# A hybrid encoder block in fp32 parts: the q/k norm's column sums taken by two fp32r products instead of one fp32 product

## The edit

The squares are now split too: ScalarE squares into `sq`, copies the rounded high part to `sqh`, GpSimd subtracts for the low part `sql`, and `qk_norm` is two fp32r products with a block matrix of ones in fp32r, `ones_r`, which VectorE makes once. `sqh` lies where `a2` of the LRU was, so the first copy waits for `om_ready`. GpSimd issues the stores of group j-3 behind the low part of group j. In ScalarE's order the square of the new group now comes first, then the root of the group before, and last the high part of group j-2, which came first before. The count of tiles of the first expert is raised to two where it is smaller (one more VectorE operation on one column in the router), with one more tile allowed in the lists. With these inputs the first expert has two tiles or more already: the kernel before relies on it, as its loop finds the first expert's weights in place at tile 1.

```diff
-    MAX_TILES = NE + (2 * T - NE) // P
-    LIST = MAX_TILES + 1
+    MAX_TILES = NE + 1 + (2 * T - NE) // P
+    LIST = MAX_TILES
...
+    sqh = at("sqh", A1 + 2 * XW, [P, 2, HALF], F32R)
+    sql = at("sql", A3, [P, 2, HALF], F32R)
...
+    ones_r = const("ones_r", [P, P], F32R)
...
-    ltok = const("ltok", [P, 32])
+    ltok = const("ltok", [P, 40])
...
# GpSimd
+            step(nc.gpsimd.memset(ltok[:, 32:40], 0.0))
...
-            for j in range(4 * NM):
-                store_qk(j)
+            def square_low(j):
+                pool.wait_ge(qk_sq_high, j + 1)
+                nc.gpsimd.tensor_tensor(sql[:, j % 2, :], sq[:, j % 2, :], sqh[:, j % 2, :].bitcast(F32),
+                                        ALU.subtract).then_inc(qk_sq_low, 1)
+
+            for j in range(4 * NM + 3):
+                if j < 4 * NM:
+                    square_low(j)
+                if j >= 3:
+                    store_qk(j - 3)
...
# ScalarE
                         g = 4 * NM + j
-                        if j >= 2:
-                            qk_high(j - 2)
                         if j < 4 * NM:
                             act.wait_ge(group_done, g + 1)
                             if j >= 2:
                                 act.wait_ge(qk_mm, j - 1)
                             A(sq[:, j % 2, :], ps[:, g % 4, :], ACT.Square).then_inc(qk_sq, 1)
+                            act.wait_ge(qk_sq, j + 1)
+                            if j == 0:
+                                act.wait_ge(om_ready, NM - 1)
+                            A(sqh[:, j % 2, :], sq[:, j % 2, :], ACT.Copy).then_inc(qk_sq_high, 1)
                         if j >= 4 * NM - 2 and j < 4 * NM:
                             unit_high(j + 4)
                         if 1 <= j <= 4 * NM:
...
                             A(rt[:, jj % 2, :], ps[:, 4 + jj % 2, :], ACT.Sqrt, scale=1.0 / HD, bias=eps[:, 0:1]).then_inc(qk_rms, 1)
+                        if j >= 2:
+                            qk_high(j - 2)
...
# VectorE, behind the splits of the normed input
+            dve.wait_ge(consts_built, 1)
+            V.tensor_copy(ones_r[:], ones_blk[:]).then_inc(ones_rounded, 1)
...
             step(V.tensor_reduce(out=ntile[:], in_=tfull[:], axis=AX.X, op=ALU.add))
+            step(V.tensor_scalar(ntile[:, 0:1], ntile[:, 0:1], 2.0, None, ALU.max))
...
# TensorE
             def qk_norm(j):
-                pe.wait_ge(qk_sq, j + 1)
+                pe.wait_ge(qk_sq_low, j + 1)
                 if j >= 2:
                     pe.wait_ge(qk_rms, j - 1)
-                mm_(ps[:, 4 + j % 2, :], ones_blk[:], sq[:, j % 2, :], start=True, stop=True).then_inc(qk_mm, 1)
+                mm_(ps[:, 4 + j % 2, :], ones_r[:], sqh[:, j % 2, :], start=True, stop=False)
+                mm_(ps[:, 4 + j % 2, :], ones_r[:], sql[:, j % 2, :], start=False, stop=True).then_inc(qk_mm, 1)
...
+            pe.wait_ge(ones_rounded, 1)
```

More of the change, by code:

```diff
@@ L291, in build_block @@
         qk_sq = sem("qk_sq")
+        qk_sq_high = sem("qk_sq_high")
+        qk_sq_low = sem("qk_sq_low")
+        ones_rounded = sem("ones_rounded")
         qk_mm = sem("qk_mm")
@@ L1290, in _ @@
                                    op1=ALU.add).then_inc(first_index, 1)
-            V.scalar_tensor_tensor(out=ltok[:], in0=ps[:, 4, 0:32], scalar=-1.0, in1=lemp[:], op0=ALU.add,
+            V.scalar_tensor_tensor(out=ltok[:, 0:32], in0=ps[:, 4, 0:32], scalar=-1.0, in1=lemp[:], op0=ALU.add,
                                    op1=ALU.add).then_inc(lists_ready, 1)
```

## What the kernel has to compute

```python
def rms_norm(x, g):
    y = x * lax.rsqrt(jnp.mean(x * x, axis=-1, keepdims=True) + EPS)
    return y * g

hn = rms_norm(h, norm1_g)
x_lru, g_lru, q, k, v = jnp.split(hn @ w_in, splits, axis=-1)        # each 512 wide
y_lru = rms_norm(rg_lru(conv(x_lru), ...) * gelu(g_lru), lru_out_g)
q = rms_norm(q.reshape(B, S, 4, 2, 64), q_norm_g)                    # mean over 64
k = rms_norm(k.reshape(B, S, 4, 2, 64), k_norm_g)
o = rms_norm(diff_attention(q, k, v, lam, slopes), sub_norm_g)
h = h + concat([y_lru, o]) @ w_out
h = h + hier_moe(rms_norm(h, norm2_g), ...)   # y += gate * (silu(x @ w_g[e]) * (x @ w_u[e])) @ w_d[e]
```

## The kernel as it stood

| | before |
|---|---|
| time, median of 3 runs | 983.15 us |
| the profiled execution: own time / span | 981.41 us / 979.4 us |
| PE, DVE, ACT, POOL busy in the span | 95%, 64%, 54%, 12% |
| mean granted TensorE clock | 0.984 of full speed |
| L1396 matmuls, 128x512, mean of one (pipelined, so that one starts before the one ahead of it has ended) | 0.40 us |
| L1064 reciprocal 128x512, mean of 16 | 3351 ns |
| L1068 scaling, L1042 low part, 128x512, mean of 16 | 751 ns, 683 ns |
| L966 low part of a weight unit, L1053 sum of squares, 128x1024 | 1221 ns, 1219 ns |
| L744 square, L752 root, L711 high part, 128x512 (ACT) | 582 ns, 680 ns, 631 ns |

### Its profile

How to read it: one execution, slowest core, us unless ns; L and a number is a source line. 1 busy time by engine, 2 the same in 40 slices (tenths; PEclk the granted TensorE clock), 3 DMA queues, 4 the chain that set the end, 5 groups by cost and what they waited for, 6 DMA issues and landing times.

```text
span 979.4 us, 13576 instructions
## 1 busy us (share of the span) xinstructions
PE 926.3 (95%) x4511; PEld 760.6 (78%) x4512; DVE 631.0 (64%) x862; ACT 527.1 (54%) x768; POOL 116.1 (12%) x164
## 2 busy tenths in 40 slices
PE   4999999999999987999999999999999999999993
PEld 3877767776878876888888788888888888888882
DVE  6655557889749998333249665756576667767541
ACT  7366655333148887322243466656565656666531
POOL 1000000111200110200000121111211111211111
PEclk8999999999999998999997999999999999999998
DMA  8211111447849700443255697979899797979923
GB/s 253 65 44 44 44 43 57 127 129 187 224 128 243 159 2 1 172 151 110 106 203 202 201 364 223 343 247 322 278 287 352 236 360 219 359 237 339 284 44 43
DMA packets 92437, 181.87 MB, mean 186 GB/s; under 512 B 13765, under 2 KB 34290, under 8 KB 92402
## 3 DMA queue, kind: packets, MB, share of 16 engines
q1 hardware_dynamic: 82498, 146.80, 45.3%
q0 software_dynamic: 9904, 34.61, 14.2%
HBM read 150.98 MB, written 30.41 MB: 185 GB/s over the span
## 4 chain that ended last, share of the span: by engine, by line
PE 75%; DVE 12%; ACT 7%; issue 3%; DMA 2%; POOL 0%; SPq 0%; DVEq 0%; ACTq 0%; POOLq 0%
PE ps L1663 40%; PE ps L1396 10%; PE ps L1493 9%; PE ps L1477 5%; DVE rt L1064 4%; PE ps L1634 2%; ACT pr L834 2%; PE ps L1571 1%; DVE pr L1129 1%; PE ps L1527 1%; PE ps L1444 1%; PE ps L1670 1%; PE ps L1510 1%; DVE st_lo L1068 1%; PE ps L1541 1%
## 5 line engine op out<-in xcount | busy, mean ns | idle before, releaser
L1180 DVE TENSOR_TENSOR wlo<-raw,whi 128x1024 fp32r<-128x1024 f32 x192 | 225.3, 1221 | 49.8 <-ACT whi L880 47.3
L880 ACT ACTIVATE whi<-raw 128x1024 fp32r<-128x1024 f32 x192 | 196.0, 1056 | 34.4 <-PE ps L1663 24.1
L1663 PE MATMUL ps<-whi,xTh 128*128 128x512 f32 x384 | 153.6, 400 | 1.7 <-DVE xTl L1340 1.7
L1663 PE MATMUL ps<-whi,xTl 128*128 128x512 f32 x384 | 150.9, 393 | 0.0
L1663 PE MATMUL ps<-wlo,xTh 128*128 128x512 f32 x384 | 149.5, 389 | 0.0
L1396 PE MATMUL ps<-hnTh,wih 128*128 128x512 f32 x256 | 108.9, 425 | 0.0
L1396 PE MATMUL ps<-hnTl,wih 128*128 128x512 f32 x256 | 101.4, 396 | 0.0
L1396 PE MATMUL ps<-hnTh,wil 128*128 128x512 f32 x256 | 101.4, 396 | 0.0
L1663 PEld LDWEIGHTS ps<-whi,xTl 128*128 128x128 f32 x384 | 72.1, 188 | 17.0
L1663 PEld LDWEIGHTS ps<-whi,xTh 128*128 128x128 f32 x384 | 72.2, 188 | 16.1 <-issue 1.9
L1663 PEld LDWEIGHTS ps<-wlo,xTh 128*128 128x128 f32 x384 | 72.2, 188 | 15.2
(11 more groups left out here) (297 smaller groups left out, 1621.8 us busy)
## 6 DMA issues: line engine op xcount, KB each, us to landing
raw<-in_w_expert_gate SPq DMA_DIRECT2D x64, 512.0 KB, 5.5
raw<-in_w_expert_up SPq DMA_DIRECT2D x64, 512.0 KB, 6.0
raw<-in_w_expert_down SPq DMA_DIRECT2D x64, 512.0 KB, 10.4
wraw<-in_w_in SPq DMA_DIRECT2D x20, 512.0 KB, 4.7
qk_rows<-st_hi POOLq DMA_DIRECT2D x16, 256.0 KB, 2.4
qk_rows<-st_lo POOLq DMA_DIRECT2D x16, 256.0 KB, 3.4
qs<-qk_rows SPq DMA_DIRECT2D x8, 512.0 KB, 10.0
kh<-qk_rows SPq DMA_DIRECT2D x8, 512.0 KB, 11.9
```

The source lines that it names most:

```text
L880: A(whi[NC * j + c][:].rearrange("p k n -> p (k n)"), raw[:, j, c, :], ACT.Copy).then_inc(hi_ready[j], 1)
L1180: V.tensor_tensor(wlo[NC * j + c][:].rearrange("p k n -> p (k n)"), raw[:, j, c, :], whi[NC * j + c][:].rearrange("p k n -> p (k n)").bitc ...
L1663: last = mm_(ps[:, bank, :], lhs[a][:, n, :], rhs, start=(n == 0 and a == 0 and w is whi), stop=(n == (KD, KD, KE)[j] - 1 and a == 1))
```

## A guess before measuring

TensorE was taken to bound the q and k groups, with VectorE keeping up. The terms -6.3 + 0.6 - 1.0 + 0.1 gave -6.6 us, a little taken off for small waits: 976.9 us, range 974.9 to 979.7.

## Timing with the edit

The kernel needs nearly the same time, 0.23% more.

The changed kernel takes 985.66 us (median; 984.48 to 989.18) against 983.59 us (981.66 to 987.71) for the kernel before in the same comparisons. The ratio is 1.0023, 95% interval 1.0012 to 1.0033: slower by 0.2%, where 976.9 us was forecast, 0.6% under the 983.15 us of the kernel before.

The account below looks back on a forecast made before the run.

Parts of the forecast that it names:

- Two fp32r products cost 0.39 us less than one fp32 product: Norm products on TensorE in the q and k groups: 0.47 instead of 0.86 us, saving 6.3 us over 16 groups.
- VectorE keeps up: In the q and k groups VectorE's own work, 5.6 us a group, stays under the 6.06 us TensorE then wants.
- VectorE slowed by the subtraction: Rival in q/k groups: GpSimd's subtraction slows VectorE over 1 us a group, pace 7 us, about 987 us; slower: 0.06.
- The high part put last lets VectorE work without waiting for ScalarE: ScalarE's order in q/k groups: the next root is ready while VectorE works, removing about 1.9 us between scaling and reciprocal.
- 0.6 us lost at the start of the groups: Start of q/k groups: the extra copy delays the LRU's last gates and the first freed banks, about 0.6 us lost.
- The last weight split comes 1 us closer to the last q/k group: End of q/k groups: the split holding the v products waits for ScalarE and comes about 1 us closer, counted -1.0 us.
- The router's operation costs 0.1 us, GpSimd's subtraction 1.4 us or more: Router's added operation: about 0.1 us; GpSimd's subtraction: 1.4 us or somewhat more, hidden behind a group's projection except the last.

## Afterwards

### Why the prediction was wrong

**The main cause: GpSimd's subtraction slowed VectorE, and the end of the q and k groups waits for VectorE.** With the subtraction left out and all other work of the change kept (the low part of the squares is then missing from the sums), the kernel took 978.26 us, 0.5% faster than before (ratio 0.9949); with it, 985.66 us. The same subtraction added to the kernel before, into a tile that nobody reads, made that kernel 0.7% slower, 991.12 us against 984.44: five VectorE operations lost 4.8 us there, and a lower granted clock behind TensorE's longer wait made up 1.6 us more. The operations hit are those with two operands in SBUF. The first such pair of the repeating groups, from the changed kernel's timeline, GpSimd's row and then VectorE's (a weight split: the low part of a block of weights):

```profile
171.41 1.65 POOL L573 TENSOR_TENSOR sql<-sq,sqh 128x512 fp32r<-128x512 f32 x1 [2.46 <-ACT sqh L762]
```

```profile
171.83 2.31 DVE L986 TENSOR_TENSOR wil<-wraw,wih 128x1024 fp32r<-128x1024 f32 x1
```

The split that takes 1.22 us alone takes 2.31. From the second reciprocal (162.5 us) to the release of the last staging buffer (232.0 us) six such operations lost 1.1 + 0.4 + 1.1 + 0.6 + 0.3 + 1.1 = 4.6 us, and the LRU's product just ahead of them 0.9 us. The two-operand operations that nothing ran beside kept their 0.68 and 1.22 us.

The Trainium skill, SBUF — State Buffer, section "Who interferes with whom", states that a VectorE instruction with two SBUF inputs contends with a GpSimd instruction that reads SBUF, that the port pair they share is locked, not divided, and that the order of issue decides which of the two waits. For the subtraction the traces agree: the reciprocal (one input) and the scaling (one input in PSUM) kept 3344 and 751 ns. The split above ended at 174.14 us, 1.08 us behind the end of the subtraction, so it did nearly all its work after it. They agree on the order too: a split that began at 161.41 us, 0.73 us ahead of a subtraction, kept 1.21 us while the subtraction took 1.64, and a subtraction that started at 157.90 us beside a scan of VectorE took 2.50 us instead of 1.29.

For another GpSimd operation they do not agree, and the measurement decides. The kernel before has a scaling of a 128x1024 tile by a constant on GpSimd, one operand, in SBUF (L574), with two-operand operations of VectorE beside it, both inputs in SBUF; GpSimd's row first:

```profile
321.69 2.78 POOL L574 TENSOR_SCALAR nd<-nd 128x1024 f32<-128x1024 f32 x1
```

```profile
322.73 1.02 DVE L1155 SCALAR_TENSOR_TENSOR pr<-pr,ra 128x768 f32<-128x768 f32 x1
323.66 1.22 DVE L1161 TENSOR_TENSOR osb<-osb,oss 128x1024 f32<-128x1024 f32 x1
```

Neither lost anything: 1.02 and 1.22 us are also what they take with nothing beside them, and GpSimd's 2.78 us is what it takes alone (2.80). It comes out so a second time, at 347 us, and in the changed kernel. The scaling and the subtraction differ in the number of operands and in the type of the result; which of these matters was not tried.

Point by point:

- *Two fp32r products cost 0.39 us less than one fp32 product, 6.3 us in 16 groups.* Right in size: 0.47 instead of 0.86 us, one group 6.07 instead of 6.46 us (16 x 0.39 is 6.2).
- *VectorE keeps up, as its own work is 5.6 us a group and TensorE wants 6.06.* This step failed, by what came on top of that work. Unhindered, one reciprocal follows the one before it after 4.64 us (162.54 to 167.18), a weight split adds 1.14 and a sum 1.13 us. Over the 12 groups from the second reciprocal to the release of the staging buffer that makes 12 x 4.64 + 6 x 1.14 + 2 x 1.13 = 64.8 us, 5.4 a group, even less than was forecast. But VectorE begins this run late, behind the LRU's last gates, and has only some 0.7 us a group (6.07 - 5.4) to catch up with TensorE. With the subtraction left out it did: its first wait of more than 0.3 us for a new root came at 208.1 us. With the subtraction the run took 232.0 - 162.5 = 69.5 us, which is 64.8 and the 4.6 us of blocked operations; VectorE was busy 9.9 of every 10 us from 160 to 230 us and never caught up.
- *VectorE slowed by the subtraction* was the prediction's way to the other side, 987 us, with a chance of 0.06 for slower. That VectorE is slowed was right, and the chance far too small. The way from there to the time was not: over 1 us a group, a pace of 7 us and banks that come free late were said, but the 12 groups lost 4.6 us in all, the pace was 5.8 us (69.5 / 12), and TensorE never waited for a bank; it lost its time at the last weight split. That 987 us lies so near the measured 985.66 is in part luck. In the rows of before the two engines read SBUF together only beside GpSimd's one-operand scaling and some very small operations, and VectorE lost nothing there. Such rows gave no price for a subtraction, and the cost was counted as nearly nothing.
- *The high part put last lets VectorE work without waiting for ScalarE.* Right: with this order alone in the kernel before, the time fell by 0.2% (0.998, interval 0.9963 to 0.9998), and with the old order in the changed kernel it rose by 9 us to 994.82. The order was needed, as the copy of 0.63 us would else stand inside VectorE's loop.
- *0.6 us lost at the start of the groups.* Too small for the profiled execution: TensorE idled 3.2 us for the gates instead of 2.1, the granted clock of 140 to 150 us was 0.68 of full speed instead of 1.00 (0.50, the level of 1.2 GHz, from 144 to 150 us), and the two fp32 gate products behind (four records) took 3.79 us instead of 2.00. VectorE's last LRU product came 3.4 us later (159.35 us instead of 156.00), for the most part by this, so it is a part of why VectorE began its run late. Undoing it alone did not help: with 12 filler matmuls in that gap the two took 2.00 us again and the kernel 987.41 us, no less. 1.1 us of the gain went to one more blocked weight split; where the rest went is open.
- *The last weight split comes 1 us closer to the last q/k group.* Missed, and by the same cause. From the last q/k projection product to the first v product it took 5.2 us before (234.52 to 239.68) and 7.4 after (233.63 to 241.07); with the subtraction left out it took 4.3 (230.49 to 234.75), 0.9 us less, as forecast. The last weights can be loaded only when VectorE has split the block of weights two before them, which frees the staging buffer that the DMA fills: released at 232.0 us, load of 6.56 us, high part 1.06 us, low part 1.24 us, v at 241.07 us. TensorE waited 3.6 us there instead of 1.1. Behind that wait the granted clock of 235 to 250 us was 0.77, before 1.00, and the way from the first v product to the first score product of attention took 276.39 - 241.07 = 35.3 us, before 272.76 - 239.68 = 33.1 us, with the subtraction left out 33.1 as well.

The view that shows the granted clock behind the wait, the windows of before and after (us, busy us and count of each engine, granted clock, DMA share, GB/s):

```profile
235.00:250.00 15.00, 13.92 (x53) 9.55 (x52) 13.72 (x12) 4.72 (x8) 2.16 (x5) 1.00 1.02 245
```

```profile
235.00:250.00 15.00, 10.87 (x34) 7.65 (x33) 14.04 (x11) 3.94 (x7) 3.43 (x5) 0.77 1.04 248
```

- *The router's operation costs 0.1 us, GpSimd's subtraction 1.4 us or more.* As said: 153 ns, and 1.43 us in the mean.

The sum that the runs give, from medians: the order about -2 us, the cheaper products with their copy about -3.4 us more (to 978.3), the subtraction +7.4 us (to 985.7). The first two come from runs made beside one another; the last does not, so it is good to about 1 us. It is also not all the blocking itself: of the two profiled executions' difference up to the first score product, 3.2 us lie at the last weight split and 2.2 us in the lower granted clock behind it; 1.9 us lie ahead of the last projection product, mostly in the lower clock at the start, which no run ties to the subtraction. What remains open is how often the clock falls at the two places in executions that were not profiled; the kernel with the filler matmuls speaks only for the first of them.

### What to carry to other kernels

A two-operand operation given to GpSimd is not free beside VectorE operations with two SBUF operands: a small subtraction of 1.3 us can cost VectorE 1.1 us, and where VectorE has less slack than that in a loop, the time is gone. Look in the profile for the very kind of operation that is to be added: the one-operand scaling that this kernel already had on GpSimd cost VectorE nothing, and said nothing of a subtraction. Before counting a saving on the busiest engine, add up the next engine's work over the very stretch in question, not its average, and follow what it releases: here it was a staging buffer whose refill stood 9 us ahead of the next stage. And when a rival can't be priced from the profile, give it a real chance, or have it measured by the cheapest run there is: the operation alone, its result unused.

### What was not expected of the hardware

A VectorE operation that began 0.42 us behind a GpSimd subtraction of 1.65 us was 1.1 us longer (2.31 instead of 1.22), while a one-operand reciprocal beside another subtraction kept 3.35 us. In the other direction the subtraction grew from 1.29 to 2.50 us behind a scan. A one-operand scaling on GpSimd, 2.78 us long, left two-operand operations of VectorE beside it at 1.02 and 1.22 us. And 1.1 us more of idle time on TensorE at 140 us (3.2 instead of 2.1) went with a granted clock of 0.68 over 10 us instead of 1.00; with the gap filled, the two fp32 products behind it took 2.00 us instead of 3.79. The length of the gap is not the whole of it: in the kernel before with only ScalarE's order changed, the same 2.1 us of idle time was followed by a clock of 0.83 over these 10 us, and the two took 3.55 us.
